# Eight modulation products of a feed-forward made as VectorE sums

## The chip, the cores and the metric

The kernel runs on one core of a Trainium2 chip, as one program. The metric is the device time of one execution in microseconds, the median of several runs. The kernel before takes 2651.29 us (three runs, 2651.22 to 2651.4).

## The reference, cut to what matters

Two blocks are computed in a row on 256 tokens of 1024 channels, each of two layers. The first block mixes three branches (a short convolution, retention, gated linear attention) and ends each layer in a gated feed-forward. The second block is modulated: each of its layers takes six vectors of 1024 numbers from a small product with a condition, once for the tokens and once for a context.

```python
def swiglu(h, w_gate, w_up, w_down):
    return (jax.nn.silu(h @ w_gate) * (h @ w_up)) @ w_down
...
    for l in range(DEPTH):
        mod_x = jax.nn.silu(c) @ ada_w[l] + ada_b[l]
        mod_c = jax.nn.silu(c_ctx) @ ada_w[l] + ada_b[l]
        sh1, sc1, g1, sh2, sc2, g2 = jnp.split(mod_x[:, None, :], 6, axis=-1)
        sh1c, sc1c, g1c, sh2c, sc2c, g2c = jnp.split(mod_c, 6, axis=-1)
```

The modulation doesn't depend on the tokens, so it can be computed at any time before it is used. `ada_w` of one layer is 1024 x 6144.

## The kernel before, in words

**Weights.** All weights come from one packed stream in units of 128x1024 numbers (eight blocks of 128x128). For each unit SP issues two loads of half a unit into one of three `raw` slots (L1000), ACT rounds it to the high part `w_hi` (L1730), and POOL subtracts to get the low part `w_lo` (L1062), half a unit at a time, into one of four slots. PE multiplies high by high, high by low and low by high. A `raw` slot is loaded again when POOL has made the low part of the unit three before; ACT writes a `w_hi` slot again when PE has finished the unit four before.

**Block 1's feed-forward** has 22 steps (t = 0 to 21). In each, PE makes a tile of the gate and a tile of the up product, one unit each, with the two halves of the activation side by side (L1127 high, L1131 low; the first step at L1185). VectorE adds the two halves (`add_halves`, L2260: first `ff_g`, then the up tile into a bank), ACT applies silu (L1841), VectorE multiplies (L2700), ACT rounds the result (L2025) and VectorE subtracts for its low part (L2694). After the steps come eight down products, then the norm. In the second layer the weight units of the feed-forward are 236 to 279: step t uses 236 + 2t and 237 + 2t.

**Modulation of block 2's first layer.** Its 48 units of 128x1024 (six parts of eight) are multiplied during block 1. `ada_places` spreads the units over places: the 24 gate steps, the stretches between, and the feed-forward steps (`FFNS`). `modulation_unit` makes four products per unit with `silu_c` (two columns: context, tokens) as the stationary operand (L1343), in four groups of columns of one bank; a part's eight units accumulate. Then VectorE copies the two rows of each group (`take_modulation`, L2418), PE turns them with two transposes (`turn_modulation`, L1354), and VectorE adds the bias (`add_modulation`, L2426). Part 5, units 40 to 47, has four units after step 3 and four after step 11 of the second layer's feed-forward. Its turn stands after step 13.

**Loads of the modulation.** They go through SP's queue too (`load_modulation`, L1019, 512 KB each), into six slots; a load waits until the unit six before has been used (`ada_used`). `load_order` sorts all loads into one queue by the weight unit after which a slot is expected to be free. SP works through it in order.

**Modulation of block 2's second layer** is made in another way, during block 2's feed-forward: VectorE multiplies each unit with one number per partition and adds it up in `late_acc` (`late_row`, L2439 for the first unit of a part, L2445 for the rest), turns it in blocks of 32 (`turn_late`, L2458), sums over 32 (`sum_late`, L2467), and PE folds the rest with four small products (`fold_late`, L1373).

Of the kernel before, what the change touches and what calls it, by code (L numbers as in the profile page):

```python
# [10 lines left out]
AX_X = mybir.AxisListType.X  # L11

P = 128
D = 1024
KD = D // P
SEQ = 256
# [3 lines left out]
DEPTH = 2  # L20
# [8 lines left out]
NFF = FF // P  # L29
# [16 lines left out]
MODS = 6  # L46
ADA_LAYER = MODS * KD
ADA_UNITS = DEPTH * ADA_LAYER
ADA_SLOTS = 6
# [6 lines left out]
FFNS = list(range(3 * KD + 3, 3 * KD + 3 + NFF))  # L56
POST2, MID2, PRE2 = FFNS[-1] + 1, FFNS[-1] + 2, FFNS[-1] + 3
# [3 lines left out]
def spread(n, places):  # L61
    out, groups = [0] * N_PLACES, -(-n // ADA_GROUP)
    for i in range(n):
        out[places[i // ADA_GROUP * len(places) // groups]] += 1
    return out


ADA_FROM = [0, 3 * KD, ADA_LAYER]


def ada_places(l):

    counts = spread(0 if l == 0 else KD, GATES[4:])
    counts[MID1], counts[PRE1] = KD - 2, 2
    for place, n in enumerate(spread(KD, FFNS[3:NFF - 3])):
        counts[place] += n
    if l < DEPTH - 1:
        counts[MID2], counts[PRE2] = KD - 2, 2
    assert sum(counts) == ADA_FROM[l + 1] - ADA_FROM[l]
    at, n = [], ADA_FROM[l]  # L80
    for more in counts:
        at.append(list(range(n, n + more)))
        n += more
    return at
# [4 lines left out]
for _l in range(DEPTH):  # L89
    _free = 0  # L90
    for _place, _units in enumerate(ADA_AT[_l]):
        for _u in _units:
            if _u % KD == KD - 1 and _place < POST2:
                _next = [p for p in GATES + FFNS if p > _place and p >= _free]
                ROWS_AT[_l, _next[0]] = TURN_AT[_l, _next[1]] = MOD_AT[_l, _next[2]] = _u // KD
                _free = _next[2]
                assert (_next[1] in GATES) == (_next[2] in GATES)
# [525 lines left out]
def mixer_stack_kernel(nc, stream, vectors, consts, decay, gla_masks, positions, x_in, ctx_in, out):  # L623
# [11 lines left out]
    class Region:  # L635
# [16 lines left out]
        def part(self, size):  # L652
# [9 lines left out]
    mod = sbuf.put("mod", [P, DEPTH, 6 * KD, 2])  # L662
    gain = sbuf.put("gain", [P, 2, KD, 2])
    silu_c = sbuf.put("silu_c", [P, KD, 2])
# [55 lines left out]
    ada_raw = [spare_lo[:, 0:4, 0:SEQ], spare_lo[:, 4:8, 0:SEQ], mix[:, 0:4, 0:SEQ], mix[:, 4:8, 0:SEQ],  # L720
               spare_hi[:, 0:4, 0:SEQ], spare_hi[:, 4:8, 0:SEQ]]
# [58 lines left out]
    late_acc = e.put("late_acc", [P, 2, 2, T2])  # L780
    late_turned = e.put("late_turned", [P, 2, 2, T2])
    late_rows = e.put("late_rows", [P, 2, KD, 4])
# [11 lines left out]
    def c_(name):  # L794
        return cst[:, CONST[name][0]:CONST[name][0] + CONST[name][1]]

    def v_(name, l, i=0, n=1):
        return vec[:, VEC[name, l][0] + i:VEC[name, l][0] + i + n]
# [21 lines left out]
    banks = [nc.alloc_psum_tensor(f"bank{i}", [P, T2], F32) for i in range(8)]  # L820
    STAT, X = banks[2], banks[3:8]

    root_col, inv_col = sd[:, T2 - 8:T2 - 4], sd[:, T2 - 4:T2]
    token_bank = [X[0], X[1], X[3], X[4]]
    head_bank = [STAT, X[4]]
# [20 lines left out]
    def sem(name):  # L846
        return nc.alloc_semaphore(name)
# [3 lines left out]
    ada_loaded = [sem(f"ada_loaded{i}") for i in range(ADA_SLOTS)]  # L851
    late_loaded = [sem(f"late_loaded{i}") for i in range(LATE_SLOTS)]
    late_used, late_summed, late_folded, late_ready = [
        sem(n) for n in ("late_used", "late_summed", "late_folded", "late_ready")]
    ada_used = sem("ada_used")
    ada_rows_out = sem("ada_rows_out")
    ada_turned = sem("ada_turned")
    mod_ready = sem("mod_ready")
# [132 lines left out]
    with nc.Block() as block:  # L991
# [81 lines left out]
        def _(pe):  # L1073
# [46 lines left out]
            def product_halves(x, c0, c1, count=1, fresh=None, more=1):  # L1120

                for i_tile in range(count):
                    t, n, b = TILES[at["tile"]], PLACE.first_out[at["tile"]], PLACE.first_block[at["tile"]]
                    acc = bank_of(n)
                    def high(k):
                        w = w_hi[:, (b + k) // UNIT % SPLIT, (b + k) % UNIT * P:((b + k) % UNIT + 1) * P]
                        return nc.tensor.matmul(acc[:, :], w, x[:, :, k, c0:c1], start=k == 0, stop=k == t.k - 1)  # L1127

                    def low(k):
                        w = w_lo[:, (b + k) // UNIT % SPLIT, (b + k) % UNIT * P:((b + k) % UNIT + 1) * P]  # L1130
                        return nc.tensor.matmul(acc[:, 0:SEQ], w, x[:, 0, k, c0:c1], start=False, stop=False)  # L1131

                    k0 = 0
                    while k0 < t.k:
                        wait_block(b + k0)
                        k1 = min(t.k, k0 + (1 if fresh and i_tile == 0 else UNIT // 2 - (b + k0) % (UNIT // 2)))
                        if fresh and i_tile == 0:
                            E.need(fresh, more)
                        if k0 == 0:
                            high(0)  # L1140
                        for k in range(k0, k1):
                            last = low(k)
                        for k in range(max(k0, 1), k1):
                            last = high(k)
                        if k1 == t.k:
                            last.then_inc(tile_done, 1)
                        elif (b + k1) % UNIT == 0:
                            last.then_inc(unit_used, 1)
                        k0 = k1
                    at["tile"] += 1  # L1150
# [182 lines left out]
            def modulation_unit(unit):  # L1333

                part, k, slot = unit // KD, unit % KD, unit % ADA_SLOTS
                acc = X[1 + part % 3]
                pe.wait_ge(ada_loaded[slot], 16 * (unit // ADA_SLOTS + 1))
                if unit == 0:
                    pe.wait_ge(silu_c_ready, 1)
                if k == 0 and part >= 3:  # L1340
                    pe.wait_ge(ada_rows_out, part - 2)
                for j in range(4):
                    last = nc.tensor.matmul(acc[32 * j:32 * j + 2, 0:ADA_COLS], silu_c[:, k, :], ada_raw[slot][:, j, :],  # L1343
                                            start=k == 0, stop=k == KD - 1)
                last.then_inc(ada_used, 1)

            def turn_modulation(part, mixers):

                pe.wait_ge(ada_rows_out, part + 1)
                pe.wait_ge(gla_o_out, GH * mixers)  # L1350
                if part:
                    pe.wait_ge(mod_ready, part)
                for j in range(2):
                    last = nc.tensor.transpose(X[4][:, j * P:(j + 1) * P], ada_rows[:, j * P:(j + 1) * P], ident)  # L1354
                last.then_inc(ada_turned, 1)

            def modulation_at(l, place):
                for unit in ADA_AT[l][place]:
                    modulation_unit(unit)
                if (l, place) in TURN_AT:  # L1360
                    turn_modulation(TURN_AT[l, place], l + 1)

            def fold_late(half, step):

# [15 lines left out]
            for l in range(DEPTH):  # L1380
# [19 lines left out]
                for step, i in mixer1(l):  # L1400
                    if step in ("g", "r", "c", "rg", "gr"):
                        n = {"g": 0, "r": 2, "c": 3, "rg": RH, "gr": GH}[step]
# [96 lines left out]
                for t in range(NFF):  # L1499
                    if t:  # L1500
                        product_halves(hl, c0, c1, 2)
                    else:
                        side_by_side(hl, c0, c1, 2, h_ready, halves=True)
                    modulation_at(l, FFNS[t])
                product_halves(hid, 0, SEQ, 1, fresh=ff_ready)
                if l == DEPTH - 1:
                    pe.wait_ge(ctx_square_sum, 1)
# [8 lines left out]
            for l in range(DEPTH):  # L1516
# [7 lines left out]
                for step, i in mixer2(l):  # L1524
# [17 lines left out]
                    elif step == "branch":  # L1542
                        b, f = i
# [664 lines left out]
        def _(dve):  # L2208
# [211 lines left out]
            def add_modulation(part):  # L2420
# [5 lines left out]
                V.tensor_tensor(mod[:, l, i:i + KD, :].rearrange("p (j c) s -> p j c s", c=2), turned, bias, ADD)\  # L2426
                    .then_inc(mod_ready, 1)

            late_chain, late_turns = [0, 0], [0, 0]

            def late_row(n, i):
# [58 lines left out]
            def modulation_at(l, place):  # L2490
                if (l, place) in MOD_AT:
                    add_modulation(MOD_AT[l, place])
                if (l, place) in ROWS_AT:
                    take_modulation(ROWS_AT[l, place])
# [9 lines left out]
            for l in range(DEPTH):  # L2504
# [184 lines left out]
                for t in range(NFF + 1):  # L2689
                    if t < NFF:  # L2690
                        add_halves(ff_g[:, t % 2, :])
                    if t:
                        dve.wait_ge(ff_hi, NFF * l + t)
                        V.tensor_tensor(hid_lo[:, t - 1, :], half_sum, hid_hi[:, t - 1, :], SUB).then_inc(ff_ready, 1)  # L2694
                    if t < NFF:
                        if t:
                            dve.wait_ge(ff_ready, NFF * l + t)
                        dve.wait_ge(tile_out, add_halves(half_sum))
                        E.need(ffg_ready)
                        V.tensor_tensor(half_sum, ff_g[:, t % 2, :], half_sum, MUL).then_inc(ff_rows, 1)  # L2700
                        modulation_at(l, FFNS[t])
                add_normed("norm_ffn_post", l)
            dve.wait_ge(mod_ready, MODS)

# [371 lines left out]
```

## Time and profile before

| | |
|---|---|
| median of the timed runs | 2651.29 us |
| the profiled execution | 2653.75 us |
| its span | 2651.8 us |
| PE busy | 2606.7 us, 98% of the span |
| POOL busy | 1663.5 us, 63% |
| VectorE (DVE) busy | 1486.6 us, 56% |
| ScalarE (ACT) busy | 1340.4 us, 51% |
| granted clock, mean | 0.998 |

The span is what the profiler saw from the first to the last instruction; the execution's time holds a little more. A share of busy time is a mean over the whole program. The second feed-forward of block 1 lies at about 805 to 998 us from the span's start, its 22 steps at about 805 to 934 us.

### The profile page before, as it was taken

The numbers are of one execution on the slowest core, as the hardware profiler recorded it, in microseconds if no ns is written. First come the engines' busy times: TensorE is split into PE (matmuls) and PEld (weight loads), VectorE is DVE, ScalarE is ACT, GpSimd is POOL, SyncE is SP. The second block draws the span as 40 slices with busy tenths as digits, with TensorE's granted clock in tenths as the row PEclk, the third lists the DMA queues.
The fourth block names the chain that finished last, engine by engine and source line by source line (L and its number), as shares of the span: only waits on it lengthen the run. The fifth ranks groups of instructions, "written<-read, shape, count | busy, mean of one in ns | idle before, by whom it ended". The sixth has DMA issues, their size and how long they took to land.

```text
span 2651.8 us, 43046 instructions
## 1 busy us (share of the span) xinstructions
PE 2606.7 (98%) x15736; PEld 2245.5 (85%) x15736; DVE 1486.6 (56%) x2545; ACT 1340.4 (51%) x2671; POOL 1663.5 (63%) x1252
## 2 busy tenths in 40 slices
PE   8999999999999999999999999999999999999999
PEld 7998788889888887876788888888888889999888
DVE  6886532388654346865533233668654965235644
ACT  6475545556655553456334343442444575445654
POOL 5779788778887884422333345456554645558887
PEclk9999999999999999999999999999999999999999
DMA  6456676545767652221222223446542423335555
GB/s 212 139 186 208 210 239 192 166 131 160 250 211 222 183 178 93 88 64 56 64 72 76 76 88 111 135 143 226 203 134 85 139 81 112 101 118 161 169 181 161
DMA packets 216445, 386.24 MB, mean 146 GB/s; under 512 B 21952, under 2 KB 49856, under 8 KB 216256
## 3 DMA queue, kind: packets, MB, share of 16 engines
q1 hardware_dynamic: 216256, 383.66, 45.7%
q8 instruction: 126, 2.06, 0.3%
q14 instruction: 63, 0.52, 0.1%
HBM read 382.53 MB, written 1.05 MB: 145 GB/s over the span
## 4 chain that ended last, share of the span: by engine, by line
PE 43%; issue 33%; POOL 17%; DVE 4%; ACT 1%; DMA 1%; POOLq 0%; SPq 0%; DVEq 0%; ACTq 0%
POOL w_lo L1062 17%; PE bank L1127 12%; PE bank L1131 6%; PE bank L1111 5%; PE bank L1113 5%; PE bank L1112 5%; PE bank L1207 1%; PE bank L1676 1%; PE bank L1208 1%; PE bank L1209 1%; PE bank L1227 1%; PE bank L1649 1%; PE bank L1429 1%; PE bank L1343 0%; ACT w_hi L1730 0%
## 5 line engine op out<-in xcount | busy, mean ns | idle before, releaser
L1062 POOL TENSOR_TENSOR w_lo<-raw,w_hi 128x512 fp32r<-128x512 f32 x1248 | 1663.3, 1365 | 977.7 <-ACT w_hi L1730 976.7
L1730 ACT ACTIVATE w_hi<-raw 128x512 fp32r<-128x512 f32 x1248 | 718.8, 623 | 294.7 <-PE bank L1113 121.6
L1111 PE MATMUL bank<-hl,w_hi 128*128 128x256 f32 (+1 forms) x1920 | 661.0, 344 | 3.6 <-ACT rq_raw L1753 2.7
L1113 PE MATMUL bank<-hl,w_lo 128*128 128x256 f32 (+1 forms) x1920 | 646.4, 337 | 0.0
L1112 PE MATMUL bank<-hl,w_hi 128*128 128x256 f32 (+1 forms) x1920 | 646.2, 337 | 0.0
L1111 PEld LDWEIGHTS bank<-hl,w_hi 128*128 128x128 f32 x1920 | 365.2, 190 | 47.1 <-issue 4.5
L1112 PEld LDWEIGHTS bank<-hl,w_hi 128*128 128x128 f32 x1920 | 365.5, 190 | 40.5 <-issue 3.6
L1113 PEld LDWEIGHTS bank<-hl,w_lo 128*128 128x128 f32 x1920 | 365.2, 190 | 38.0
L1127 PE MATMUL bank<-hl,w_hi 128*128 128x512 f32 x1296 | 361.4, 395 | 0.8 <-POOL w_lo L1062 0.5
L1127 PEld LDWEIGHTS bank<-hl,w_hi 128*128 128x128 f32 x1296 | 221.6, 188 | 31.7 <-issue 3.1
L1131 PEld LDWEIGHTS bank<-hl,w_lo 128*128 128x128 f32 x1296 | 197.7, 188 | 27.6
L1131 PE MATMUL bank<-hl,w_lo 128*128 128x256 f32 x1296 | 205.3, 280 | 0.0
L1127 PE MATMUL bank<-hid,w_hi 128*128 128x512 f32 x462 | 135.1, 397 | 0.0
L1111 PE MATMUL bank<-y,w_hi 128*128 128x256 f32 (+1 forms) x408 | 131.1, 321 | 0.5 <-ACT gate L1753 0.5
L1113 PE MATMUL bank<-y,w_lo 128*128 128x256 f32 (+1 forms) x408 | 129.1, 316 | 0.0
L1112 PE MATMUL bank<-y,w_hi 128*128 128x256 f32 (+1 forms) x408 | 129.0, 316 | 0.0
L2192 ACT ACTIVATE fc<-bank,vec 128x512 f32<-128x512 f32 (+1 forms) x88 | 59.0, 671 | 135.3 <-PE bank L1113 103.3
L2805 DVE SCALAR_TENSOR_TENSOR bank<-z,vec,bank 128x512 f32<-128x512 f32 (+1 forms) x232 | 123.1, 616 | 0.0
L3021 DVE SCALAR_TENSOR_TENSOR fc<-bank,vec,fc 128x510 f32<-128x510 f32 (+1 forms) x88 | 54.1, 615 | 106.0 <-ACT fc L2192 106.0
L1207 PE MATMUL bank<-w_hi,hl 128*128 128x256 f32 x384 | 110.6, 288 | 0.9 <-ACT mv L1760 0.9
L2934 DVE TENSOR_SCALAR wgt<-bank,gcol 128x256 f32<-128x256 f32 (+1 forms) x64 | 31.6, 505 | 139.4 <-PE bank L1676 118.1
L1208 PE MATMUL bank<-w_lo,hl 128*128 128x256 f32 x384 | 108.6, 283 | 0.0
(353 smaller groups left out, 4224.7 us busy)
## 6 DMA issues: line engine op xcount, KB each, us to landing
raw<-stream SPq DMA_DIRECT2D x1248, 256.0 KB, 3.0
mix<-stream SPq DMA_DIRECT2D x64, 512.0 KB, 4.7
spare_lo<-stream SPq DMA_DIRECT2D x16, 512.0 KB, 5.2
spare_hi<-stream SPq DMA_DIRECT2D x16, 512.0 KB, 5.7
xs<-x_rows SPq DMA_DIRECT2D x4, 256.0 KB, 5.0
xs<-ctx_rows SPq DMA_DIRECT2D x1, 1024.0 KB, 5.9
out_rows<-xs SPq DMA_DIRECT2D x8, 128.0 KB, 2.8
dec<-decay SPq DMA_DIRECT2D x1, 768.0 KB, 6.8
```

Source lines behind the costliest of these rows:

```text
L1062: nc.gpsimd.tensor_tensor(w_lo[:, unit % SPLIT, part], raw[:, unit % RAW, part], w_hi[:, unit % SPLIT, part], ALU.subtract).then_inc(lo_re ...
L1111: nc.tensor.matmul(acc, wh, x[:, 0, k, c0:c1], start=k == 0, stop=False)
L1112: nc.tensor.matmul(acc, wh, x[:, 1, k, c0:c1], start=False, stop=False)
L1113: last = nc.tensor.matmul(acc, wl, x[:, 0, k, c0:c1], start=False, stop=k == t.k - 1)
L1127: return nc.tensor.matmul(acc[:, :], w, x[:, :, k, c0:c1], start=k == 0, stop=k == t.k - 1)
L1131: return nc.tensor.matmul(acc[:, 0:SEQ], w, x[:, 0, k, c0:c1], start=False, stop=False)
L1207: nc.tensor.matmul(acc, h_hi[:, k, c:c + P], wh, start=k == 0, stop=False)
L1208: nc.tensor.matmul(acc, h_hi[:, k, c:c + P], wl, start=False, stop=False)
L1730: nc.scalar.activation(w_hi[:, n % SPLIT, part], raw[:, n % RAW, part], ACT.Copy).then_inc(hi_ready, 1)
L2192: nc.scalar.activation(fc[:, t % 2, j, cols], rows, ACT.Identity, bias=v_("ffn_conv_b_2", l, i), scale=v_("ffn_conv_w_2", l, 2 * NFF + i)) ...
L2805: C.do(V.scalar_tensor_tensor(out, z, w, y, MUL, ADD))
L3021: C.do(V.scalar_tensor_tensor(y[:, :, 1:], u[:, :, 0:SEQ - 1], w[0], y[:, :, 1:], MUL, ADD))
```

## The change

The eight units of part 5 (40 to 47) are no longer multiplied by PE. In the second layer's feed-forward one unit now belongs to each of steps 1, 3, ... 15 (`SUMS_FROM + 2 * k`), for the order of the loads. VectorE takes unit 40 + k in two steps: in step 1 + 2k it multiplies it with the context's column of `silu_c` and adds it to one half of `late_acc`, in step 2 + 2k the same with the tokens' column into the other half. The second of the two frees the slot (`ada_used`). In step 17 it turns both halves in blocks of 32, in step 18 it sums them over 32 into `late_rows`. After the last step PE folds them with four small products into one bank (`fold_sums`), before the down products, and VectorE adds the bias from there (`add_sums`), before the norm. The copy, the turn and the add of part 5 are gone. Nothing changes for the first layer or for the other parts.

```diff
+SUMS_FROM, SUMS_PART = 1, MODS - 1
...
-    for place, n in enumerate(spread(KD, FFNS[3:NFF - 3])):
-        counts[place] += n
+    if l < DEPTH - 1:
+        for place, n in enumerate(spread(KD, FFNS[3:NFF - 3])):
+            counts[place] += n
+    else:
+        for k in range(KD):
+            counts[FFNS[SUMS_FROM + 2 * k]] += 1
...
-            if _u % KD == KD - 1 and _place < POST2:
+            if _u % KD == KD - 1 and _place < POST2 and _u // KD != SUMS_PART:
...
                 for unit in ADA_AT[l][place]:
-                    modulation_unit(unit)
+                    if unit // KD != SUMS_PART:
+                        modulation_unit(unit)
...
+            def fold_sums():
+                pe.wait_ge(sums_reduced, 1)
+                pe.wait_ge(ada_rows_out, SUMS_PART)
+                for j in range(4):
+                    last = nc.tensor.matmul(sums_folded_rows[32 * j:32 * j + 32, :, :], c_("fold"), late_rows[:, :, :, j],
+                                            start=True, stop=True)
+                last.then_inc(sums_folded, 1)
...
                     modulation_at(l, FFNS[t])
+                if l == DEPTH - 1:
+                    fold_sums()
                 product_halves(hid, 0, SEQ, 1, fresh=ff_ready)
...
+            def sums_at(t):
+                step = t - SUMS_FROM
+                if 0 <= step < 2 * KD:
+                    k, i = step // 2, step % 2
+                    unit = SUMS_PART * KD + k
+                    slot = unit % ADA_SLOTS
+                    acc = late_acc[:, i, :, :].rearrange("p a (b n) -> p (a b) n", n=SEQ)
+                    dve.wait_ge(ada_loaded[slot], 16 * (unit // ADA_SLOTS + 1))
+                    if step == 0:
+                        dve.wait_ge(silu_c_ready, 1)
+                    if k == 0:
+                        last = V.tensor_scalar(acc, ada_raw[slot], silu_c[:, k, i:i + 1], None, MUL)
+                    else:
+                        C.settle(sums_chain[i])
+                        last = V.scalar_tensor_tensor(acc, ada_raw[slot], silu_c[:, k, i:i + 1], acc, MUL, ADD)
+                    if i:
+                        last.then_inc(ada_used, 1)
+                        dve.wait_ge(ada_used, unit + 1)
+                    else:
+                        sums_chain[i] = C.do(last)
+                elif step == 2 * KD:
+                    C.settle(sums_chain[0])
+                    for i in range(2):
+                        sums_chain[i] = C.do(V.transpose(late_turned[:, i, :, :], late_acc[:, i, :, :]))
+                elif step == 2 * KD + 1:
+                    C.settle(sums_chain[1])
+                    for i in range(2):
+                        blocks = late_turned[:, i, :, :].rearrange("p a (b n) -> p (a b) n", n=32)
+                        last = V.reduce_sum(late_rows[:, i, :, :].rearrange("p c j -> p (c j)"), blocks, AX_X)
+                    last.then_inc(sums_reduced, 1)
...
                         modulation_at(l, FFNS[t])
+                        if l == DEPTH - 1:
+                            sums_at(t)
+                if l == DEPTH - 1:
+                    add_sums()
                 add_normed("norm_ffn_post", l)
```

## Rows read from the trace of the kernel before

**Rows 1.** The page, part 1: busy time, share of span, instructions

```profile
PE 2606.7 (98%) x15736; PEld 2245.5 (85%) x15736; DVE 1486.6 (56%) x2545; ACT 1340.4 (51%) x2671; POOL 1663.5 (63%) x1252
```

**Rows 2.** One feed-forward step; us, busy PE, PEld, DVE, ACT, POOL; clock, DMA, GB/s

```profile
844.15:849.75 5.60, 5.60 (x33) 4.89 (x32) 2.25 (x5) 2.89 (x6) 5.04 (x5) 1.00 0.62 189
```

**Rows 3.** Waits, 826 to 934 us: total us, times, longest

```profile
POOL w_lo L1062 <- ACT w_hi L1730: 13.8, 18, 2.6
```

**Rows 4.** Timeline of POOL in block 1's second feed-forward: start, us

```profile
812.49 20.07 POOL L1062 TENSOR_TENSOR w_lo<-raw,w_hi 128x512 fp32r<-128x512 f32 x16 [0.59 <-ACT w_hi L1730]
...
840.29 5.04 POOL L1062 TENSOR_TENSOR w_lo<-raw,w_hi 128x512 fp32r<-128x512 f32 x4 [0.55 <-ACT w_hi L1730]
...
939.32 15.14 POOL L1062 TENSOR_TENSOR w_lo<-raw,w_hi 128x512 fp32r<-128x512 f32 x12 [4.73 <-ACT w_hi L1730]
```

**Rows 5.** Timeline of PE: unit 240's first product

```profile
816.64 0.48 PE L1127 MATMUL bank<-hl,w_hi 128*128 128x512 f32 x1
```

**Rows 6.** Timeline of DVE, same feed-forward: product of step 2, `ff_g` sums

```profile
823.40 0.43 DVE L2700 TENSOR_TENSOR bank<-ff_g,bank 128x256 f32<-128x256 f32 x1
...
825.32 0.69 DVE L2260 TENSOR_REDUCE ff_g<-bank 128x256 f32<-128x512 f32 x1 [1.41 <-PE bank L1127]
...
832.96 0.69 DVE L2260 TENSOR_REDUCE ff_g<-bank 128x256 f32<-128x512 f32 x1 [3.53 <-PE bank L1127]
...
885.34 0.69 DVE L2260 TENSOR_REDUCE ff_g<-bank 128x256 f32<-128x512 f32 x1 [1.16 <-PE bank L1127]
...
891.16 0.69 DVE L2260 TENSOR_REDUCE ff_g<-bank 128x256 f32<-128x512 f32 x1 [1.71 <-PE bank L1127]
...
896.76 0.69 DVE L2260 TENSOR_REDUCE ff_g<-bank 128x256 f32<-128x512 f32 x1 [1.41 <-PE bank L1127]
```

**Rows 7.** Timeline of PE in block 2's first feed-forward, around a fold

```profile
1792.32 0.39 PE L1112 MATMUL bank<-hid,w_hi 128*128 128x512 f32 x1
1792.55 0.40 PE L1113 MATMUL bank<-hid,w_lo 128*128 128x512 f32 x1
1792.88 0.26 PE L1373 MATMUL bank<-late_rows,cst 128*32 128x16 f32 x8
1793.07 0.50 PE L1111 MATMUL bank<-hid,w_hi 128*128 128x512 f32 x1
```

**Rows 8.** One tile, `late_acc`: ns min/median/max, first and last start

```profile
L2445 DVE SCALAR_TENSOR_TENSOR late_acc<-mix,silu_c,late_acc x56: 1273/1318/2310, 1688.6 to 1959.3; 128x1024 f32<-128x1024 f32 x56
```

**Rows 9.** Timeline of DVE and of POOL, block 2: three sums together

```profile
1793.78 5.98 DVE L2445 SCALAR_TENSOR_TENSOR late_acc<-mix,silu_c,late_acc 128x1024 f32<-128x1024 f32 x3
1791.67 9.24 POOL L1062 TENSOR_TENSOR w_lo<-raw,w_hi 128x512 fp32r<-128x512 f32 x5 [7.03 <-ACT w_hi L1730]
```

**Rows 10.** The same, around two transposes and around two reductions

```profile
1758.11 3.81 POOL L1062 TENSOR_TENSOR w_lo<-raw,w_hi 128x512 fp32r<-128x512 f32 x3
1759.97 2.36 DVE L2458 STREAM_TRANSPOSE late_turned<-late_acc 128x1024 f32<-128x1024 f32 x2
1766.60 2.34 DVE L2467 TENSOR_REDUCE late_rows<-late_turned 128x32 f32<-128x1024 f32 x2
1766.84 1.30 POOL L1062 TENSOR_TENSOR w_lo<-raw,w_hi 128x512 fp32r<-128x512 f32 x1 [4.91 <-ACT w_hi L1730]
```

**Rows 11.** Timeline of SP's queue: unit 245's second half; load 46, then unit 250

```profile
820.09 0.33 SPq L1000 DMA_DIRECT2D raw<-stream  x1
...
830.47 0.55 SPq L1019 DMA_DIRECT2D spare_hi<-stream  x1
831.35 0.33 SPq L1000 DMA_DIRECT2D raw<-stream  x1
```

**Rows 12.** DMA issues, 830 to 837 us: count, KB each, median us to landing

```profile
raw<-stream SPq DMA_DIRECT2D x4, 256.0 KB, 3.8
spare_hi<-stream SPq DMA_DIRECT2D x2, 512.0 KB, 4.6
```

**Rows 13.** Timeline of ACT, one half unit

```profile
818.07 0.63 ACT L1730 ACTIVATE w_hi<-raw 128x512 fp32r<-128x512 f32 x1 [0.74 <-DMA raw<-stream]
```

More of the change, by code:

```diff
@@ L821, in mixer_stack_kernel @@
     STAT, X = banks[2], banks[3:8]
+    sums_folded_rows = X[1 + SUMS_PART % 3][:, 0:2 * KD].rearrange("p (s c) -> p s c", s=2)
     root_col, inv_col = sd[:, T2 - 8:T2 - 4], sd[:, T2 - 4:T2]
@@ L855, in mixer_stack_kernel @@
     ada_used = sem("ada_used")
+    sums_reduced = sem("sums_reduced")
+    sums_folded = sem("sums_folded")
     ada_rows_out = sem("ada_rows_out")
@@ L2427, in add_modulation, with add_sums @@
                     .then_inc(mod_ready, 1)
+            def sums_at(t):
[28 more added lines that the diff above has]
+                    last.then_inc(sums_reduced, 1)
+            def add_sums():
+                dve.wait_ge(sums_folded, 1)
+                l, c = SUMS_PART // MODS, SUMS_PART % MODS * KD
+                bias = v_("ada_b_2", l, c, KD).unsqueeze(2).to_broadcast([P, KD, 2])
+                V.tensor_tensor(mod[:, l, c:c + KD, :], sums_folded_rows.rearrange("p s c -> p c s"), bias, ADD)\
+                    .then_inc(mod_ready, 1)
+            sums_chain = [0, 0]
             late_chain, late_turns = [0, 0], [0, 0]
```

## The prediction

> **What bounds the kernel now.** I read the page's busy shares first, then the second feed-forward of block 1 by itself, because the change lies there alone. Over the whole program the matmul engine (PE) is busy 98% of the span [rows 1], and inside one feed-forward step it is busy for all of it: 5.60 us of 5.60, at a granted clock of 1.00 [rows 2]. The reader is to see the second number of that row, too: POOL, which makes the low half of every weight, is busy 5.04 us of the same 5.60. So PE sets the pace, and POOL is only 0.56 us per step behind it. The waits of this stretch say the same: POOL waits 13.8 us, in 18 gaps, for ACT's `w_hi`, and ACT gets to that when PE gives a weight slot back [rows 3]. VectorE is busy 2.25 us of a step [rows 2]. It looks free, but what it does there reads PSUM for its large operand.
>
> POOL does not enter this feed-forward with its full lead. At the start it runs 16 half units without a pause, 20.07 us, which is 1.254 us each; later each group of four starts 0.55 us after the one before ended, because no slot was free [rows 4]. So from there the lead is all that the four weight slots allow. At unit 241 it is still short: the third half of the sixteen, unit 241's first, ends near 816.3, and PE, which starts unit 240 at 816.64 [rows 5], wants unit 241 at 819.4, 3.1 us later.
>
> **What the change removes.** Units 40 to 43 were multiplied after step 3, units 44 to 47 after step 11, and the turn stood after step 13. The time from one first-half sum of `ff_g` to the next is a step: 896.76 - 891.16 = 5.60 us. With four units in it, it is 832.96 - 825.32 = 7.64; with the turn, 891.16 - 885.34 = 5.82 [rows 6]. The second group of four is taken like the first. So PE loses 2 x 2.04 + 0.22 = 4.30 us of work, all of it on the path. A VectorE copy and the small add beside it go as well; nothing waited for them.
>
> **What it adds on PE.** Four fold products, once. The same fold in block 2 stands between two large products that begin 1793.07 - 1792.55 = 0.52 us apart, where 1792.55 - 1792.32 = 0.23 is usual [rows 7]: 0.29 us. Its wait costs nothing: the reductions are due in step 18, and three steps, 16.8 us, follow before PE reaches the fold. Behind that wait stand the down products; VectorE's own wait for the fold (before the next norm) is answered 0.3 us after PE is through.
>
> **What it adds on VectorE.** Sixteen passes over 128x1024 (one per step, steps 1 to 16), two transposes in step 17, two reductions in step 18. The block 2 sums have the same shape: 1.27 us least, 1.32 median, 2.31 longest [rows 8]. With 2.25 us busy in a step of 5.60 they fit; the next `ff_g` sum comes at most about 0.9 us later than now, and the feed-forward turns over three banks, so PE has nearly 5 us before it wants that one back. I count nothing for VectorE's own time. If that cover were gone, 0.9 us per step would be the price.
>
> **What it adds to POOL.** This is the term that matters. These sums have both large operands in SBUF, as POOL's subtraction has. In block 2, where three stand close together (5.98 us for the three), POOL's five halves take 9.24 us [rows 9]; at 1.254 each they would take 6.27, so each sum costs POOL (9.24 - 6.27) / 3 = 0.99 us. Beside the two reductions POOL's first half takes 1.30 us, and three halves around the two transposes take 3.81 [rows 10], so I count nothing for those four (at the price of a sum they would cost at most 0.99 - 0.56 us of lead each, at a point where the lead grows). The place has no row of its own for the sum, since no SBUF-only sum runs in this feed-forward. The bounds of the price are 0, if the sums always fall into POOL's gaps, and 1.27, the sum's own time. I take 0.99, the nearest row. The two first passes are plain multiplications; I count them in as the rest, which changes nothing, since they come before the point where the lead is set anew (next part).
>
> The Trainium skill, SBUF — State Buffer, "Who interferes with whom", says that a VectorE instruction with two SBUF inputs and a GpSimd instruction that reads SBUF shut each other out, for the whole instruction. By that rule the price is 1.27 and not 0.99; what that gives is the third case below.
>
> **What moves on SP's queue.** Modulation loads 46 and 47 take the slots of units 40 and 41, and stand in the one queue with the weight loads. In the kernel before both wait for a PE product that is over when SP gets there. After, load 46 stands between weight units 245 and 246 and waits for VectorE's second pass over unit 40, in step 2; load 47 stands between 249 and 250 and waits for the second pass of step 4. All weight loads behind them wait, too. SP reaches load 46 at 820.09 + 0.33 [rows 11]. The second pass of step 2 starts after 823.40 + 0.43 [rows 6] and ends near 825.2. For load 47: two steps later, 823.83 + 11.2 = 835.03, a pass of about 1.8 behind one of POOL's, so 836.8. The weight load goes 831.35 - 830.47 = 0.88 after the modulation load [rows 11]: 837.7. It lands 3.8 us later with such a load beside it [rows 12]: 841.5. ACT's half takes 0.63 [rows 13]: 842.1. POOL's takes 1.25: 843.4. PE, at 2.80 per unit from 816.64, wants unit 250 at 844.64. So the wait doesn't stop PE, but it cuts the lead to 1.2 us (the same sum for unit 246 gives 831.8 against 833.4). The pass of step 5 falls into POOL's pause there.
>
> **The sum.** Eleven passes are left (steps 6 to 16). Each takes 0.99 us from POOL, and each step gives 5.60 - 5.04 = 0.56 back: 11 x 0.43 = 4.7 us. The lead pays 1.2 of it, PE stands still for the other 3.5, from about step 9 on. Steps 17 to 21 rebuild 5 x 0.56 = 2.8 us of lead. After the feed-forward POOL has a pause of 4.73 us now [rows 4] (ACT is at its squares), so that it starts behind by 2.8 there costs nothing. Together: -4.30 + 0.29 + 3.5 = -0.5 us. The profiled execution took 2653.75 us with a span of 2651.80; the three timed runs have a median of 2651.29, that is 2.46 less. A difference carries over: 2651.29 - 0.5 = 2650.8 us. A change under 0.2%, 5.3 us, can't be told from none.
>
> **The rivals.**
> - The sums cost POOL nothing that reaches PE. For it: POOL has 0.56 us of pause in every step, and a lead. Against it: the row of three sums. Then -4.30 + 0.29 = -4.0, 2647.3 us.
> - The load 46 and 47 waits bite harder or not at all. If the weights behind load 47 land as late as a 512 KB load (4.6 us, [rows 12]) and the pass runs long, the lead is 0 at unit 250, and all of 4.7 is stall: +0.7, 2652.0 us. If they don't matter, the lead at step 3 is some 3.3 and 14 x 0.43 = 6.0 is due: stall 2.7, -1.3, 2650.0 us.
> - Slower: POOL is shut out for the whole pass, 1.27. Then 11 x (1.27 - 0.56) = 7.8, less 1.2, is 6.6 us of stall: +2.6, 2653.9 us. It decides from the price at which the stall eats 4.0 us: (4.0 + 1.2) / 11 + 0.56 = 1.03 us per pass, hardly above the 0.99 that I use. For it: the passes of 2.31 us, which show that each waits for the other. Against it: in those five halves the loss was 0.99. To be slower by 0.2% the price would have to be (9.3 + 1.2) / 11 + 0.56 = 1.51, more than a pass lasts.
> - That the change does not do what it says: the eight units must be gone from PE. Nothing in the diff leaves them in; a late reduction at the fold is the only way that their time could come back, and it is 16.8 us early.
>
> **How the numbers follow.** Forecast (sums at about 0.99, stall about 3.5): 0.55. No cost: 0.18. Loads bite differently: 0.12. Whole pass: 0.15. All these lie within 0.2% of 2651.29, that is between 2646.0 and 2656.6; what is left outside is something not seen here. Faster by over 0.2%: 0.03. Within: 0.92. Slower: 0.05. The range reaches from a little under the no-cost case to the whole-pass case: 2646.9 to 2653.9.
>
> **What would show it.** The products of the eight units gone; sixteen new passes, and beside each of steps 3 to 16 one POOL half of about 2.2 us instead of 1.29. The step from `ff_g` to `ff_g` stays 5.60 until about step 8 and is then about 6.0 until step 16, and 5.60 again; PE's waits for POOL in this stretch are about 3.5 us, where there are none now. SP waits some 5 us before load 46 and some before load 47. The forecast is wrong in its price if the steps stay at 5.60 throughout, and wrong in its bound if VectorE's `ff_g` sum, and not POOL, is what PE waits for.

## The result, and the profile after

The changed kernel takes 2660.58 us (median of 8 runs, 2655.61 to 2665.12); the kernel before takes 2651.26 us beside it (8 runs, 2650.02 to 2653.27). The ratio is 1.0031, with a 95% interval of 1.0020 to 1.0041: 5.3 to 10.9 us slower. The prediction was 2650.8 us, with a range of 2646.9 to 2653.9. The profiled execution of the changed kernel took 2658.68 us.

The busy shares on the page answer to [rows 1]. PE has 58 products fewer and is busy as long as before, VectorE has 32 us more, POOL 15. Nothing here tells why the time grew.

```profile
span 2656.6 us, 42971 instructions
PE 2606.9 (98%) x15678; PEld 2243.2 (84%) x15678; DVE 1518.8 (57%) x2564; ACT 1339.2 (50%) x2671; POOL 1678.6 (63%) x1252
```

Spans of single executions differ by several microseconds in stages that the change does not touch, so the stage is measured by itself, between two marks on the timelines: PE's first product of the feed-forward (805.25 before, 801.72 after), and POOL's restart after its pause of 16 us at the end of the down products. The second mark is the row below, of before and then of after (start, length, idle time before it).

```profile
1014.69 2.54 POOL L1062 TENSOR_TENSOR w_lo<-raw,w_hi 128x512 fp32r<-128x512 f32 x2 [16.05 <-ACT w_hi L1730]
```

```profile
1018.55 2.55 POOL L1070 TENSOR_TENSOR w_lo<-raw,w_hi 128x512 fp32r<-128x512 f32 x2 [16.06 <-ACT w_hi L1750]
```

From mark to mark it is 209.44 us before and 216.83 after: +7.39 us, within the interval of the timed difference. The 22 steps (first product of the stage to first down product) went from 127.66 to 133.89 us, +6.23; the down products lost another 1.16.

Where in the steps the time lies is seen from PE's timeline, in the distance from the first product with the low part (`w_lo`) of one weight unit to that of the next. It is worked out from the single products of the trace; 2.80 us is the pace without any wait, and 4.83 and 3.02 are the modulation products and the turn that the change removes.

```
         units 246-249      249->250   250->251   251-264                 every second, 264-272   274-277
before   2.80               2.80       2.80       2.80 (4.83, 3.02 once)  2.80                    2.80
after    2.80, 2.95, 2.94   7.34       5.12       2.80                    3.18 to 3.20            2.96, 2.95, 3.31, 2.95
```

So there are two losses: a single one of 6.86 us at unit 250 (7.34 + 5.12 - 2 x 2.80), and small ones, 3.2 us in all: some 0.4 us per step from unit 264 on (1.9), 1.0 at units 274 to 277, and 0.3 before unit 250. The first loss was not foreseen at all. The next views follow it, PE first (start, length, `xcount`, idle time and what ended it).

```profile
840.62 1.09 PE L1135 MATMUL bank<-hl,w_hi 128*128 128x512 f32 x4
845.72 0.79 PE L1135 MATMUL bank<-hl,w_hi 128*128 128x512 f32 x1 [4.01 <-DVE bank L2280]
846.31 1.05 PE L1139 MATMUL bank<-hl,w_lo 128*128 128x256 f32 x4
851.43 0.64 PE L1139 MATMUL bank<-hl,w_lo 128*128 128x256 f32 x4
```

PE stands still for 4.01 us at the first product of unit 250, and the one that lets it go is VectorE's sum of an up tile, which frees the bank. Behind the wait the same four products take 1.05 us instead of 0.64, until 851.43. The windows show the granted clock there (columns: busy us of PE, PEld, VectorE, ACT, POOL; then the clock, the DMA share and GB/s):

```profile
830.00:840.00 10.00, 10.00 (x57) 8.27 (x57) 6.20 (x7) 3.19 (x7) 9.28 (x6) 1.00 0.25 73
840.00:850.00 10.00, 5.99 (x24) 4.94 (x23) 3.63 (x6) 4.61 (x10) 6.31 (x5) 0.73 0.77 247
850.00:860.00 10.00, 10.00 (x54) 8.56 (x54) 7.97 (x10) 3.54 (x9) 10.00 (x7) 0.93 0.57 181
```

The mean of 0.73 lies between the two levels, 1.2 and 2.4 GHz; with the times of the products it says full speed until PE stopped, and the lower level when it began again. From 845.72 to 851.43 are 5.71 us. The same products take 3.05 us two units later (854.01 to 857.05, single products of the trace), so 2.7 us are lost to the clock; the other 4.2 of the 6.86 are the stop, from product to product.

VectorE is late because it waits itself. Its timeline, steps 4 and 5:

```profile
836.02 1.35 DVE L2464 SCALAR_TENSOR_TENSOR late_acc<-spare_hi,silu_c,late_acc 128x1024 f32<-128x1024 f32 x1
837.40 0.69 DVE L2280 TENSOR_REDUCE ff_g<-bank 128x256 f32<-128x512 f32 x1
844.50 0.42 DVE L2755 TENSOR_TENSOR hid<-bank,hid 128x256 fp32r<-128x256 f32 x1 [6.41 <-ACT hid L2045]
844.97 0.70 DVE L2280 TENSOR_REDUCE bank<-bank 128x256 f32<-128x512 f32 x1
```

It waits 6.41 us for ACT's rounded `hid`, where 1.80 is usual. And ACT, which could have rounded it at once, stands in its own queue at weights that have not landed:

```profile
838.13 0.42 ACT L1861 ACTIVATE ff_g<-ff_g 128x256 f32<-128x256 f32 x1 [2.63 <-DVE ff_g L2280]
842.95 1.25 ACT L1750 ACTIVATE w_hi<-raw 128x512 fp32r<-128x512 f32 x2 [4.41 <-DMA raw<-stream]
844.11 0.37 ACT L2045 ACTIVATE hid<-bank 128x256 fp32r<-128x256 f32 x1
```

In step t ACT's order is: silu, then the two halves of the next weight unit (`next_tile`), and only then `hid` of step t - 1. The late weights alone would have stopped PE for most of that time: POOL begins the low part of unit 250 at 843.66 (its row is shown further down) and has the first half at about 844.9, 3.2 us after PE stopped. VectorE's sum is through at 845.67 and ends the wait.

The weights (unit 250) are the ones that stand in SP's queue behind modulation load 47. SP's waits from 805 to 945 us, and its timeline there:

```profile
SPq L1027 <- DVE late_acc L2464: 7.3, 1, 7.3
SPq L1027 <- DVE late_acc L2461: 4.0, 1, 4.0
```

```profile
821.38 0.55 SPq L1027 DMA_DIRECT2D spare_hi<-stream  x1
821.98 8.14 SPq L1008 DMA_DIRECT2D raw<-stream  x8
837.40 0.55 SPq L1027 DMA_DIRECT2D spare_hi<-stream  x1
837.99 20.61 SPq L1008 DMA_DIRECT2D raw<-stream  x16
```

Load 47 waits 7.3 us for VectorE's pass of step 4, the second over unit 41 (836.02 + 1.35 = 837.37). That closes a ring: VectorE's pass, SP's load, the weights behind it, ACT's split of them, `hid` behind the split, VectorE's next step. It went round twice. Load 46 had made VectorE wait 5.61 us for `hid` in step 3, and so made the pass of step 4, and with it load 47, later still:

```profile
828.23 0.42 DVE L2755 TENSOR_TENSOR hid<-bank,hid 128x256 fp32r<-128x256 f32 x1 [5.61 <-ACT hid L2045]
```

The 0.4 us per step are the foreseen part. POOL's timeline after the gap answers to [rows 4]: 52 halves without a pause, where the kernel before has a pause in each group of four. VectorE's step 8, from `ff_g` to `ff_g`, answers to [rows 2]: it lasts 6.11 us, and POOL is busy for all of it. PE makes 36 products in that time and not 33, so here it still lives on its lead; it loses time from unit 264 on.

```profile
843.66 77.11 POOL L1070 TENSOR_TENSOR w_lo<-raw,w_hi 128x512 fp32r<-128x512 f32 x52 [3.88 <-ACT w_hi L1750]
```

```profile
859.26:865.37 6.11, 6.11 (x36) 5.32 (x35) 4.21 (x7) 2.77 (x6) 6.11 (x5) 1.00 0.53 181
```

Twelve passes (steps 5 to 16) lie in the 77.11 us. Without them 52 halves would take 52 x 1.254 = 65.2; so each pass cost POOL (77.11 - 65.2) / 12 = 0.99 us, as [rows 9] gave.

Units 274 to 277 belong to steps 19 and 20, behind the passes, where the prediction had steps of 5.60 us again. VectorE's transposes in step 17 and reductions in step 18 are longer than a pass of about 2.0 us:

```profile
917.41 2.37 DVE L2473 STREAM_TRANSPOSE late_turned<-late_acc 128x1024 f32<-128x1024 f32 x2
923.67 2.34 DVE L2478 TENSOR_REDUCE late_rows<-late_turned 128x32 f32<-128x1024 f32 x2
```

POOL has pauses again there (0.64 us before 921.40, 1.21 before 927.66), and PE's weight loads wait for VectorE's sums alone, 1.6 us from 915 to 936.

Last, PE waits 0.5 us more at the start of the down stage, for VectorE's squares of the context. VectorE enters that stage late: its last `hid` of the stage comes 3.2 us after the first down product.

```profile
944.17 0.70 PE L1528 MATMUL bank<-work,cst 128*128 128x256 f32 x2 [0.53 <-DVE work L2303]
```

### The profile page after: what moved, and what is told of

It is laid out like the page before. It is cut to its first block, busy times and chain, and to the rows that moved or that the text cites. A ratio compares the mean times of both kernels' runs of the same rounds, so it can differ in the third digit from the quotient of the medians.

```text
span 2656.6 us, 42971 instructions
## 1 busy us (share of the span) xinstructions
PE 2606.9 (98%) x15678; PEld 2243.2 (84%) x15678; DVE 1518.8 (57%) x2564; ACT 1339.2 (50%) x2671; POOL 1678.6 (63%) x1252
## 3 DMA queue, kind: packets, MB, share of 16 engines
HBM read 382.53 MB, written 1.05 MB: 144 GB/s over the span
## 4 chain that ended last, share of the span: by engine, by line
PE 43%; issue 34%; POOL 18%; DVE 3%; ACT 2%; DMA 1%; POOLq 0%; DVEq 0%; SPq 0%; ACTq 0%
POOL w_lo L1070 18%; PE bank L1135 12%; PE bank L1139 6%; PE bank L1119 5%; PE bank L1121 5%; PE bank L1120 5%; PE bank L1215 1%; PE bank L1216 1%; PE bank L1217 1%; PE bank L1696 1%; PE bank L1235 1%; ACT w_hi L1750 1%; DMA raw<-stream 1%; PE bank L1669 1%; PE bank L1447 1%
```

## The experiments

The theory (the ring): the 6.86 us come from loads 46 and 47, which now wait for VectorE, by way of ACT's order; whichever leg is cut, they go. The rival: VectorE's own work is too long for the step (2.25 us and a pass of up to 2.33), and SP's wait only comes with it. Under both, POOL's price of 0.99 us per pass makes most of the rest. The kernels cut the ring at three places, remove POOL's price alone, and do both. "Stage" is the time from mark to mark, as above, in each kernel's own trace against 209.44 in before; "steps" is the part up to the first down product, 127.66 in before.

**Both loads later.** Loads 46 and 47 get their places in SP's queue four weight units later, where the passes that they wait for are over.

```diff
+        if l == DEPTH - 1:
+            used = used[:-KD] + [u + 4 for u in used[-KD:]]
```

> The changed kernel, but loads 46 and 47 stand two steps later in SP's queue (behind weight units 249 and 253), so that VectorE's passes of steps 2 and 4 are over when SP gets there. Theory A (a ring of waits: SP holds the weights for VectorE's pass, ACT holds the rounding of VectorE's own hidden rows behind those weights, VectorE then gives PE's bank back late, and the clock falls): the gap of 6.9 us at units 249 to 251 is gone, what is left is POOL's loss of about 0.4 us per step after the lead is used, some 3 us; the time is 2649 to 2651.5. Theory B (the passes themselves, by POOL's loss or by VectorE's longer step, make the whole stall): the time stays at 2657 to 2661.

Measured: 2654.45 us, ratio 1.0007 (0.9998 to 1.0016); steps 127.19, stage +0.74. SP waits for no pass any more, and no unit takes more than 3.31 us: the gap is gone. POOL's part stays. From unit 262 on every second unit takes 3.2 us, and POOL runs 51 halves at a mean of 1528 ns. The time is above what was expected; of that the trace shows 1.2 us, lost as in the changed kernel in the down stage, and the rest was not found.

**VectorE's pass in another place.** The pass is issued right after the `ff_g` sum, ahead of the wait for `hid`.

```diff
                         add_halves(ff_g[:, t % 2, :])
+                        if l == DEPTH - 1:
+                            sums_at(t)
...
                         modulation_at(l, FFNS[t])
-                        if l == DEPTH - 1:
-                            sums_at(t)
```

> The changed kernel with SP's order kept, but each pass stands right behind VectorE's first-half sum of its step, ahead of its wait for ACT, where VectorE waits 1.79 us anyway. Theory A: the pass of step 2 and of step 4 no longer hangs on ACT's queue, SP hardly waits, the 6.9 us are gone: 2649 to 2652. If VectorE's step length of 6.0 us (not POOL's) were what costs 0.4 us per step later on, that goes too, and the time is about 2647.5; if it is POOL, PE's waits are then for POOL and the 3 us stay. Theory B with POOL: 2657 or more, since POOL's loss per pass is the same.

Measured: 2651.02 us, ratio 1.0002 (0.9993 to 1.0011); steps 126.93, stage -0.95. The loads of SP wait 0.7 and 0.2 us, since the passes come earlier, and there is no gap. PE's waits are now put down to POOL (view of waits, 860 to 925 us: total, times, longest):

```profile
PEld bank L1139 <- POOL w_lo L1070: 4.0, 7, 0.6
```

That speaks against the rival: VectorE's work is the same and PE doesn't wait for it. VectorE's step is shorter all the same, since the pass now fills a part of its wait for `hid`; the excess behind the lead is 3.1 us, so POOL's price alone is enough for it.

**The sums in PSUM.** The accumulator moves from `late_acc` to four banks, each pass becomes two of 512 columns. SP's order and ACT's order stay.

```diff
-                    acc = late_acc[:, i, :, :].rearrange("p a (b n) -> p (a b) n", n=SEQ)
+                    accs = [X[1 + 2 * i + a][:, :].rearrange("p (b n) -> p b n", n=SEQ) for a in range(2)]
+                    raws = [ada_raw[slot][:, 2 * a:2 * a + 2, :] for a in range(2)]
...
-                        last = V.scalar_tensor_tensor(acc, ada_raw[slot], silu_c[:, k, i:i + 1], acc, MUL, ADD)
+                    for a in range(2):
...
+                            last = V.scalar_tensor_tensor(accs[a], raws[a], silu_c[:, k, i:i + 1], accs[a], MUL, ADD)
```

> The changed kernel with SP's order kept, but the sums build up in four PSUM banks, two passes of 128x512 instead of one of 128x1024, so that one large operand is not in SBUF. If POOL's loss of 0.99 us per pass comes from two SBUF operands, POOL's halves are 1.29 us throughout the stretch after step 2 and the late 0.4 us per step are gone. Theory A: SP's wait before load 47 and a part of the gap at unit 250 remain, since the ring is the same and only the pass is shorter by up to 0.8 us: 2648 to 2656. Theory B: 2647 to 2648.

Measured: 2655.26 us, ratio 1.0015 (1.0006 to 1.0024); steps 130.42, stage +2.48. POOL's price is gone (groups by line on POOL, 840 to 915 us, first of the changed kernel and then of this one: count, busy us, mean ns, idle time before):

```profile
L1070 POOL TENSOR_TENSOR w_lo<-raw,w_hi 128x512 fp32r<-128x512 f32 x48 | 72.0, 1538 | 4.0 <-ACT w_hi L1750 3.9
```

```profile
L1070 POOL TENSOR_TENSOR w_lo<-raw,w_hi 128x512 fp32r<-128x512 f32 x52 | 65.7, 1296 | 9.4 <-ACT w_hi L1750 9.4
```

All units behind the gap take 2.80 us, but the gap stays, with its fallen clock (0.87 in 840 to 850 us, 0.83 in 845 to 855):

```profile
847.00 0.50 PE L1135 MATMUL bank<-hl,w_hi 128*128 128x512 f32 x1 [4.18 <-DVE bank L2280]
```

So gap and price are two things. A smaller stop stands at the first load as well: unit 245 to 246 takes 3.53 us. The two passes of 512 columns take 1.41 us together, where the passes that the two loads wait for in the changed kernel take 0.98 and 1.35, so this run doesn't show what the length of a pass does to the gap. A half of POOL takes 1290 ns in the kernel before in the same stretch.

**Both.** The sums in PSUM and the loads four units later (the two diffs above).

> Both: the sums in PSUM and the two loads two steps later. Theories A and POOL's loss together: no stall is left in the feed-forward, PE's units are 2.80 us throughout, and the time is 4 us under the kernel before: 2646.5 to 2648. If it stays above 2650, a third cost is there that neither names.

Measured: 2648.34 us, ratio 0.9990 (0.9981 to 0.9999); steps 123.65, stage -4.32. All units take 2.80 us. Without either loss the steps take 127.66 - 123.65 = 4.01 us less than before; the prediction's 4.30 less 0.29 is 4.01.

**Which load.** Load 46 alone is put two units later; then load 47 alone four units later.

```diff
+            used[-KD] += 2
```

> The changed kernel with load 46 alone moved, behind weight unit 247; load 47 stays ahead of unit 250. If the two waits work in series (load 46 makes VectorE's step 3 late by some 5.6 us, and only so the pass of step 4, for which load 47 waits, comes late enough to empty PE's banks): the pass of step 4 is about 2.8 us earlier, the gap at unit 250 shrinks from 6.9 us (clock included) to about 1.5, feed-forward 128 to 129 us, time 2652 to 2654. If load 47's wait alone does it: gap of 5 us or more, time 2656 to 2660.

Measured: 2656.54 us, ratio 1.0017 (1.0008 to 1.0026); steps 132.62, stage +5.82. SP waits 5.8 us once, for load 47, and units 249 to 251 take 6.32 and 4.23 us, 4.95 too much. I had expected the gap to need both waits in a row: it does not. VectorE waits 8.11 us for `hid`, and its sum frees the bank at 845.33. POOL has its first low half of unit 250 at 843.15, so in this kernel VectorE holds PE for 2.2 us longer than the late weights do.

```profile
844.17 0.42 DVE L2758 TENSOR_TENSOR hid<-bank,hid 128x256 fp32r<-128x256 f32 x1 [8.11 <-ACT hid L2048]
```

```diff
+            used[1 - KD] += 4
```

> The changed kernel with load 47 alone moved, behind weight unit 253; load 46 stays ahead of unit 246. Series theory: VectorE's step 3 is late by about 5.6 us as in the changed kernel, but PE has banks enough for that once; no gap over 1 us, feed-forward 127 to 128 us, time 2650 to 2653. If load 46's wait is the cause and load 47's only where it shows, a gap of several us appears near units 247 to 250 all the same.

Measured: 2655.16 us, ratio 1.0015 (1.0006 to 1.0024); steps 129.20, stage +2.54, which is more than expected. The ring goes round once (VectorE waits 5.12 us for `hid`, in step 3), and PE doesn't stop for it, but the lead is gone sooner: every second unit takes 3.2 us from unit 252 on, where it is 262 with both loads later. So load 47 makes the gap, and load 46 adds to it and uses up lead. PE's lead covers the one and not the other for two reasons that the traces of the two show: VectorE comes to the wait on time in step 3 here (its sum had waited 0.57 us for PE), and 1.5 us late in step 5 there (835.37, where the sum of step 3 at 822.65 and two steps of 5.60 give 833.85); and the wait itself is 3.0 us longer there (8.11 against 5.12), since ACT has the weights behind load 47 later: 5.2 us after SP goes on, and the second half 2.1 us after that, where the weights behind load 46 took 4.3.

**ACT's order alone.** ACT rounds `hid` of step t - 1 before it splits the next weight unit. SP's queue and VectorE's order are those of the changed kernel.

```diff
                         on_sum(ff_g[:, t % 2, :], ACT.Silu, 1.0, ffg_ready)
-                        next_tile()
-                        E.later(tile_done, 1)
                     if t:
...
                         nc.scalar.activation(hid_hi[:, t - 1, :], half_sum, ACT.Copy).then_inc(ff_hi, 1)
+                    if t < NFF:
+                        next_tile()
+                        E.later(tile_done, 1)
```

> The changed kernel, SP's order and VectorE's code kept; on ACT alone the rounding of the last step's hidden rows comes before the splitting of the up tile's weight unit, no longer behind it. Ring theory: SP waits as before for the passes of steps 2 and 4 (some us each), but VectorE's step no longer hangs on those weights, PE gets its banks, the gap of 6.9 us is gone, and what is left is POOL's 0.4 us per step: feed-forward 127 to 128 us, time 2650 to 2653, PE's late waits put down to POOL. If the weights that come late are the cause by themselves (POOL's or ACT's lateness, not VectorE's), the gap stays: 2656 to 2660.

Measured: 2652.16 us, ratio 1.0003 (0.9994 to 1.0012); steps 127.74, stage -0.32. SP still waits for both passes in this kernel, and ACT still waits for the weights behind them, but `hid` has gone ahead:

```profile
836.68 0.37 ACT L2043 ACTIVATE hid<-bank 128x256 fp32r<-128x256 f32 x1
840.67 0.63 ACT L1750 ACTIVATE w_hi<-raw 128x512 fp32r<-128x512 f32 x1 [3.63 <-DMA raw<-stream]
```

PE has no gap. SP's second wait from 805 to 945 us is shorter, too, 3.3 us in place of 7.3, so load 47 and the weights behind it go 4 us sooner, counted from the stage's first product. That is what the ring says. But it means that the run shows ACT's order as the cause of the gap, and not how much of it is the late bank and how much the late weights.

```profile
SPq L1027 <- DVE late_acc L2462: 4.0, 1, 4.0
SPq L1027 <- DVE late_acc L2465: 3.3, 1, 3.3
```

What is left is the price on POOL, as it was forecast: every second unit takes 3.2 us from units 253 and 254 on, which are in steps 8 and 9, and PE's waits from 805 to 945 us name POOL.

```profile
PEld bank L1139 <- POOL w_lo L1070: 5.7, 10, 0.6
```

**ACT's order and PSUM.** The two diffs together, with SP's queue as in the changed kernel.

> The same on ACT, with the sums in PSUM. Ring theory and POOL's price together: no stall, units 2.80 us throughout, feed-forward 123.5 to 124 us, time 2646.5 to 2648.5, though SP still waits for the passes. If SP's waits bite by themselves, a gap of a us or more is left near unit 246 or 250.

Measured: 2647.23 us, ratio 0.9983 (0.9974 to 0.9992); steps 123.61, stage -4.44. This version beats both kernels, by 2.1 to 6.9 us against the one before. SP still waits 4.9 and 2.8 us in it, and ACT for the weights behind it, but PE waits for nothing from 805 to 930 us. A step of it beside [rows 2]: POOL 5.55 us busy of 5.60, PE all of it.

```profile
844.15:849.75 5.60, 5.60 (x34) 4.90 (x33) 4.56 (x9) 3.69 (x8) 5.55 (x5) 1.00 0.60 198
```

**ACT's order in the kernel before.** The edit of ACT's order above, in the kernel before, to see whether the order itself is worth something.

> The kernel before, with ACT's order of the ring experiment alone (hidden rows rounded before the up tile's weight unit is split), in both layers. If that order only cuts the ring, it gives nothing here, since no unit of PE's waits for VectorE in this stretch: feed-forward 127.7 us, time within 1 us of the kernel before, and all of the gain of the best version belongs to the sums. If it helps by itself, 2 us or more.

Measured: 2650.96 us, ratio 0.9998 (0.9989 to 1.0008); stage -0.11. It is worth nothing where no weights are late.

**All three edits.**

> The sums in PSUM, the two loads two steps later, and the hidden rows first on ACT. Each cut of the ring alone has already brought the feed-forward to 123.6 us with the sums in PSUM, which is the removed work less the fold; both together can give no more: 123.6 us, time 2646.5 to 2648.5. A shorter one would mean that a wait is left in either.

Measured: 2648.43 us, ratio 0.9990 (0.9981 to 0.9999); steps 123.71, stage -4.35. With ACT's order put right, moving the loads as well brings nothing.

**The changed kernel once more,** unaltered, on the chip of the last two.

> The changed kernel itself once more, for its spread and its gap. The ring: a gap of 4 us or more before unit 250, and the unit behind it slow; time 2656 to 2662. If the gap comes only in some executions, this one's differs by several us from the first (7.34 and 5.12 us for the two units).

Measured: 2660.01 us (5 runs, 2657.39 to 2662.67), ratio 1.0035 (1.0021 to 1.0049); steps 135.09, stage +8.70. The gap is there again, 8.59 and 3.95 us for the units 249 to 251, 6.94 too much, with the same wait on VectorE (PE's waits, 805 to 945 us):

```profile
PE bank L1135 <- DVE bank L2280: 5.3, 1, 5.3
```

In this execution POOL has the first low half of unit 250 at 844.8, 3.0 us after PE stopped, and VectorE's sum frees the bank 2.2 us later, at 847.0.

## Why the prediction was wrong

**What the change removes and PE's fold: right.** The 4.30 us less 0.29 are what the steps lose, against the kernel before, when nothing else stands in the way (127.66 - 123.65 and 127.66 - 123.61). The fold waits for nothing in VectorE's queue; it stands between two products as in [rows 7].

```profile
935.42 0.26 PE L1377 MATMUL bank<-late_rows,cst 128*32 128x16 f32 x8
935.61 0.50 PE L1135 MATMUL bank<-hid,w_hi 128*128 128x512 f32 x1
```

**The price on POOL: right.** 0.99 us per pass was taken and 0.99 measured. The stall that came of it was forecast as 3.5 us. In the kernel with ACT's order put right, where no gap stands before it, it is 127.74 - 123.65 = 4.1, from step 8 on. That kernel comes near the forecast, -0.5 us: -0.32 from mark to mark, of which the steps are +0.08 and the down products -0.40, which were not foreseen. That the small losses of the changed kernel add up to 3.2 us is luck: the gap gave POOL time to get ahead, so that the price tells from unit 264 (step 14) on and costs 1.9, and the rest has other causes. The rival without any price, 2647.3 us, is what the sums in PSUM give with ACT's order put right (2647.23), but not this kernel. The rival with the whole pass as the price would make the stall 6.6 us; 4.1 was measured. The Trainium skill, SBUF — State Buffer, "Who interferes with whom", has the two shut each other out for the whole instruction. The trace agrees with it in kind and not in size, with 0.99 us of a pass that takes 1.27 alone. With the accumulator in PSUM the price is gone: 1296 ns for a half in place of 1538, and 1290 in the kernel before.

**SP's queue: wrong.** This is the step that failed: "So the wait doesn't stop PE, but it cuts the lead to 1.2 us". The prediction had load 47 let go at 836.8, 31.55 us after the stage's first product. With ACT's order put right it is let go 31.63 us after it (835.62 - 803.99). In the changed kernel it is 35.68 (837.40 - 801.72), 4.1 us later, which is more than the lead of 1.2 us that the sum had left. The chain that I followed went one way: pass, load, weights, ACT's split, POOL, PE. I did not ask what else stood behind ACT's split. It was `hid`, and VectorE's next step, and so the next pass: the chain was a ring, and load 47 waited for a pass that had itself waited, in step 3, for the weights behind load 46 (5.61 us).

**VectorE's own time, "I count nothing": wrong.** The cover that I named, three banks and nearly 5 us, was there against a sum that is 0.9 us late. It was not there against a VectorE that stands 6.41 us at `hid`. The sum of busy times was no measure of it: 2.25 us and a pass fit into 5.60, but a step of VectorE is also its waits. In the step shown (step 8) it is 4.21 us busy, and 1.79 more go to the wait for `hid`: 6.0, and hardly a pause. In the changed kernel the late steps are therefore bound twice, by POOL and by the loop of VectorE and ACT. The view of waits names VectorE in it (PE's weight loads wait 2.6 us for its `ff_g` sums from 860 to 937 us), and POOL where VectorE is early; the size is the same. VectorE's `ff_g` sum in POOL's place is what the prediction gave as the sign of a wrong bound. Which of the two bounds weighs more in the changed kernel and in the one with later loads was not separated. The 1.0 us at units 274 to 277, after the last pass, is VectorE's lateness: with the pass moved or ACT's order put right these units take 2.80 us.

**The clock: not in the sum.** 2.7 of the 6.86 us are lost in products at the lower level after the stop.

**After the steps: nearly right.** POOL's pause hides its own lateness, as forecast. VectorE's lateness costs 0.5 us at the context's squares, and PE waits 0.3 us more than before for POOL further on. The stage's last 1.16 us are not all found.

The sum with the terms measured: -4.30 + 0.29 + 6.86 + 3.2 + 1.16 = +7.2 us, against +7.39 from mark to mark. The medians of the timed runs differ by 9.3 us (5.3 to 10.9); what lies outside the stage was not found. The two profiled executions of the changed kernel differ by 1.2 us in the steps, with a stop of 4.01 us in one and 5.3 in the other, though units 249 to 251 lose nearly the same in both, 6.86 and 6.94.

The sign was reversed by one mechanism. The prediction gave 0.12 to "Loads bite differently", with 0.7 us over the time before as its worst, since it priced them with a pass that comes on time, and not with one that waits for late weights itself.

## What to carry to other kernels

When a load's slot is freed by another engine than before, follow the wait past the first engine that needs the loads behind it: list what stands behind that engine's wait in its own queue, and see whether any of it feeds the engine that frees the slot. If it does, the wait feeds itself and can grow from one load to the next (SP's was 4.0 and then 7.3 us here). Putting ready work ahead of an instruction that waits for a transfer cuts such a ring without touching the loads; here that was worth some 8 us (2660.58 to 2652.16), and nothing in the kernel that had no ring.

## What the hardware showed that was not expected

After PE had stood still for 4.01 us its clock came back at the lower level, and stayed there for 5.7 us with PE at work all the time: 0.73 and 0.93 in the windows, and 1.05 us instead of 0.64 for four products. A stop of 4.01 us cost 6.86. In other profiles stops of 3.3 us (load 46 later), 4.18 (sums in PSUM) and 5.3 (the changed kernel again) cost 4.95, 6.00 and 6.94, that is 1.6 to 2.9 us beyond the stop.

Weight loads issued right behind the long wait of the queue took 5.2 us to land in the median, against 3.8 in [rows 12] (DMA issues from 836 to 843 us: count, KB each, median us to landing):

```profile
raw<-stream SPq DMA_DIRECT2D x6, 256.0 KB, 5.2
```
